# Attention scores of a decoder layer issued one projection later

## The chip, the cores and the metric

One Trainium2 chip, all 8 of its cores, no traffic between them. Core 2b + h computes half h (2,048 tokens) of sequence b. The metric is device microseconds of the slowest core, median of 3 runs.

## The reference

One layer on x of shape (4, 4096, 1024), float32. Cut to the branch that the change touches:

```python
h = rmsnorm(x, g_mix)
z = h @ w_in
rq, rk, rv, rg, aq, ak, av, gl = jnp.split(z, IN_OFFSETS, axis=-1)
ret_branch = (jax.nn.silu(rg) * rmsnorm(retention_chunkwise(rq, rk, rv))) @ w_ret_out
# per head group g: (window, dilation) = (128,1), (512,4), (2048,16); 4 heads of 128
aq, ak = rotate(rmsnorm(aq)), rotate(rmsnorm(ak))
# strided subsequences, blocks of 128 queries against own and previous block of keys
s = einsum('qd,kd->qk', aq, ak) * 128 ** -0.5     # masked by distance
o = softmax(s) @ av                               # groups merged by their denominators
x = x + (gate_r * ret_branch + gate_a * (o @ w_att_out)) @ w_o
x = x + square(relu(rmsnorm(x, g_mlp) @ w_up)) @ w_down
return x + sigmoid(rmsnorm(x, g_ple) @ w_ple_gate) * (p @ w_ple_proj)
```

## The kernel before

Each engine has its own program, and semaphores join them. The order of the work on every engine is one list, `SEQ`: events with planned times, sorted once, and each engine picks from it those that are its own. The attention stage runs from about 320 to 703 us of the span, after the retention stage and ahead of the gates, in steps of one key block: K and V are projected (8 matmuls each), and in an "own" step Q too; 48 steps have a Q, 16 in each of the groups with dilation 16, 4 and 1, in this order. K and Q go through two multiplies (VectorE, `ab`), an addition (GpSimd, `add`), squares for the norm (ScalarE, `sq`), a logarithm and an exponential (ScalarE, `ln`), for Q a scaling (VectorE, `sc`), and a transposing DMA (`dt`) into `sb_kst` and `sb_qT`. The scores `S` of block q wait for these two; then follow the exponential `ex` (ScalarE), in the first two groups a mask `mk` (VectorE), the product with the values `U` (TensorE), and `ut` (VectorE). `S` of a block stands two steps behind its Q, and `S` and the four events behind it are planned at fixed distances from one time `s`.

Of the kernel before, what the change touches and what calls it, by code (L numbers as in the profile page):

```python
# [14 lines left out]
NT = 16  # L15
# [3 lines left out]
ATT_SCALE = 128.0 ** -0.5  # L19
GROUPS = ((2, 16), (1, 4), (0, 1))  # L20
NT2 = 2 * NT
LAG = 9.4
LAG_DT = 5.0
STEP_OWN = 6.9
STEP_PRE = 3.9
# [158 lines left out]
class Att:  # L184


    def __init__(self):
        self.steps = []
        n = q = 0
        at = 0.0  # L190
        ev = []
        for gi, (g, d) in enumerate(GROUPS):
            span = 128 * d
            for r in range(d):
                if g == 2 and 2 <= r < 14:
                    ev += [(at, "w_second", r - 2)]
                if g == 0:
                    ev += [(at + 3.5 + 6.1 * n, *(("w_tro", n + 6) if n < 2 else ("w_part", n - 2))) for n in range(18)]
                for j in range(-1, TOK // span):
                    own = j >= 0  # L200
                    m = len(self.steps)
                    st = dict(g=g, gi=gi, d=d, base=TOK + j * span + r, own=own, q=q if own else None, nk=n)
                    ev += [(at, "zk", m), (at + 1.8, "zv", m), (at + 3.6, "vc", m), (at - 12.0, "tab", m), (at - 2.75, "tb", m),
                           (at + (8.0 if own else 4.35), "ln", m)]
                    ev += self.item(n, at + 1.75)
                    n += 1
                    if own:
                        st["nq"] = n
                        e = at + 5.4
                        ev += [(at + 3.6, "zq", m)]  # L210
                        ev += self.item(n, e)
                        n += 1
                        s = e + (LAG + 1.6 if q < 3 * NT - 1 else 7.0)
                        ev += [(s, "S", q), (s + 0.5, "ex", q), (s + (4.5 if g else 3.4), "U", q), (s + (5.1 if g else 4.0), "ut", q)]
                        if g:
                            ev += [(s + 1.8, "mk", q)]
                        if q == 2 * NT - 3:
                            ev += [(s + 3.0, "am", 0)]
                        if g == 1:
                            ev += [(s - 5.0, "ut_in", q)]  # L220
                        if g == 0:
                            ev += [(s - (14.0 if j == 0 else 7.5), "mg_in", j), (s + 4.5, "ob", j), (s + 7.6, "ob_st", j)]
                            if 8 <= j < 12:
                                ev += [(at + 1.75 + LAG_DT + 0.01, "oT_part", j - 8)]
                        q += 1
                        at += STEP_OWN
                    else:
                        at += STEP_PRE
                    self.steps.append(st)
            self.steps[-1]["last"] = True  # L230
            if gi == 0:
                ev += [(at + 0.1 + 6.8 * n, "w_third", n) for n in range(12)] + [(at + 81.7 + 6.8 * n, "w_tro", n) for n in range(6)]
            if gi == 2:
                ev += [(e - 1.85, "w_g67", 0), (e + 1.8, "w_g67", 1), (s + 0.6, "w_next", 2)]
        self.end = at
        ev += [(s + 0.51, "sig_set", 0), (e + 0.2, "k_turn", m), (e + 5.9, "q_turn", q - 1)]
        self.e_last = e
        self.item_step = {}
        for m, st in enumerate(self.steps):
            self.item_step[st["nk"]] = m  # L240
            if st["own"]:
                self.item_step[st["nq"]] = m
        self.events = ev
        self.n = n
# [2049 lines left out]
```

## Time and profile before

| | before |
|---|---|
| median of 3 runs (lowest to highest) | 1467.01 us (1464.98 to 1470.31) |
| the profiled execution's own time | 1466.67 us |
| its span, slowest of 8 cores (all: 1457.6 to 1465.6) | 1465.6 us |
| TensorE busy | 1410.4 us (96%) |
| VectorE, ScalarE, GpSimd busy | 671.7, 629.8, 737.3 us |
| 550 to 600 us (attention): TensorE, ScalarE, VectorE, GpSimd busy | 44.81, 37.32, 33.74, 35.84 of 50 us |
| the same window: granted clock, DMA share | 1.00, 0.95 |
| 750 to 800 us (gates): TensorE busy | 50.00 of 50 us |

A busy share near 1 with short idle gaps means that only the gaps can be removed; "idle before <- releaser" and the view of waits tell how long each gap was and what ended it. Here the other engines are busy for 67 to 75% of the attention stage, and for much less behind it.

### The profile page before, as it was taken

To read this page: it belongs to the slowest core of one execution; us is meant where nothing else is said; L and a number is where in the kernel's file an instruction comes from. 1 tells how busy PE (TensorE), PEld (TensorE's weight loads), DVE (VectorE), ACT (ScalarE), POOL (GpSimd) and SP (SyncE) were. 2 spreads that over 40 slices of the span, in tenths; PEclk is the share of its full clock that TensorE was granted. 3 is DMA by queue.
4 is the path that set the end of the run, shared out by engine and by line. 5 is a ranking of instruction groups with operands and counts; after the bars stand their busy time and mean duration, and the time that the engine had idled before them with its cause. 6 is when DMAs were issued, how large, how long until landed. Compare 5 with 4: busy or idle time off the path is not lost.

```text
span 1465.6 us, 26303 instructions; the slowest of 8 cores (1457.6 to 1465.6 us)
## 1 busy us (share of the span) xinstructions
PE 1410.4 (96%) x7308; PEld 704.2 (48%) x7308; DVE 671.7 (46%) x1043; ACT 629.8 (43%) x2170; POOL 737.3 (50%) x753
## 2 busy tenths in 40 slices
PE   4999999999999899899999999999999999999998
PEld 1445554556665455444444444444444444444443
DVE  3646787565666677666323333302302302302554
ACT  4844444467777788677322222231031031033222
POOL 3747777767767677676312212363063063065454
PEclk9999999999999999999999999999999999999999
DMA  9994465936556988989951221779033033002444
GB/s 258 221 185 98 87 123 123 136 81 122 124 110 128 165 173 160 173 156 161 153 126 49 46 66 43 131 128 144 0 58 58 1 58 58 1 15 39 124 120 123
DMA packets 239485, 158.44 MB, mean 108 GB/s; under 512 B 159600, under 2 KB 217072, under 8 KB 239344
## 3 DMA queue, kind: packets, MB, share of 16 engines
q1 hardware_dynamic: 194800, 108.88, 32.3%
q0 software_dynamic: 44544, 47.88, 24.0%
q8 instruction: 64, 1.05, 0.3%
q14 instruction: 77, 0.63, 0.1%
HBM read 148.09 MB, written 19.14 MB: 114 GB/s over the span
## 4 chain that ended last, share of the span: by engine, by line
PE 84%; DMA 4%; DVE 3%; ACT 3%; issue 3%; POOL 2%; SPq 1%; ACTq 0%; DVEq 0%; POOLq 0%
PE pz L941 48%; PE ps L941 24%; PE pt L941 3%; DMA sb_qT<-sb_qkf 2%; PE po L941 2%; ACT sb_E L1463 1%; POOL sb_kf L1809 1%; DMA sb_wk<-w_in 1%; PE ps L1148 1%; PE po L1168 1%; DVE sb_qkf L1625 1%; ACT pz L1433 1%; DVE sb_tA L1612 1%; PE po L1169 1%; PE po L1010 0%
## 5 line engine op out<-in xcount | busy, mean ns | idle before, releaser
L941 PE MATMUL pz<-sb_wb,sb_hT_own 128*128 128x512 bf16 x1384 | 319.4, 379 | 2.4 <-ACT sb_v L1392 1.4
L1778 POOL TENSOR_TENSOR sb_aT<-sb_rl 128x512 bf16<-128x512 f32 x128 | 133.6, 1046 | 242.9 <-ACT sb_rl L1343 242.7
L941 PE MATMUL ps<-sb_wdn,sb_aT 128*128 128x512 bf16 x1024 | 223.6, 379 | 0.0
L941 PE MATMUL pz<-sb_actT,sb_wu 128*128 128x512 bf16 x1024 | 221.8, 379 | 0.9 <-ACT sb_rl L1343 0.9
L1343 ACT ACTIVATE sb_rl<-pz 128x512 f32<-128x512 f32 x128 | 76.4, 597 | 312.4 <-PE pz L941 308.3
L941 PEld LDWEIGHTS pz<-sb_wb,sb_hT_own 128*128 128x128 bf16 x1384 | 149.0, 111 | 128.2 <-issue 4.3
L1702 DVE TENSOR_TENSOR sb_x_t<-ps,sb_x_t 128x512 f32<-128x512 f32 x64 | 44.3, 692 | 264.1 <-PE ps L941 264.1
L941 PEld LDWEIGHTS pz<-sb_actT,sb_wu 128*128 128x128 bf16 x1024 | 100.1, 98 | 121.9 <-issue 1.3
L941 PEld LDWEIGHTS ps<-sb_wdn,sb_aT 128*128 128x128 bf16 x1024 | 100.2, 98 | 120.8
L1899 POOL TENSOR_TENSOR sb_qkf<-sb_tA,sb_tB 128x512 bf16<-128x512 f32 x69 | 98.1, 1422 | 74.6 <-DVE sb_tB L1614 71.5
L1463 ACT ACTIVATE sb_E<-ps,sb_rsK 128x128 bf16<-128x128 f32 x384 | 104.5, 383 | 40.8 <-PE ps L1148 40.8
L1475 ACT ACTIVATE sb_gr<-pz,sb_bgT 128x512 f32<-128x512 f32 x63 | 43.2, 687 | 170.7 <-PE pz L941 170.6
L1433 ACT ACTIVATE pz<-pz 128x128 f32<-128x128 f32 x352 | 97.5, 291 | 33.4 <-DVE sb_tB L1614 33.4
L941 PE MATMUL pz<-sb_hT_own,sb_Wg 128*128 128x512 bf16 x488 | 110.4, 379 | 0.3 <-ACT sb_gr L1475 0.3
L1679 DVE TENSOR_TENSOR sb_m<-ps,sb_gr 128x512 f32<-128x512 f32 x63 | 43.3, 691 | 107.6 <-PE ps L941 102.9
L941 PE MATMUL pz<-sb_wb,sb_hT_pre 128*128 128x512 bf16 x376 | 89.1, 384 | 2.2 <-ACT sb_hT_pre L1369 1.4
L1612 DVE TENSOR_TENSOR sb_tA<-pz,sb_cg 128x512 f32<-128x512 f32 x88 | 60.3, 686 | 60.0 <-PE pz L941 31.3
L1884 POOL TENSOR_TENSOR sb_cg<-sb_tab,sb_gs 128x256 f32<-128x256 f32 (+1 forms) x69 | 85.2, 1235 | 0.3 <-POOL sb_gs L1877 0.2
L1899 POOL TENSOR_TENSOR sb_tA<-sb_tA,sb_tB 128x512 f32<-128x512 f32 x48 | 61.0, 1270 | 40.9 <-DVE sb_tB L1614 40.7
L941 PEld LDWEIGHTS pz<-sb_hT_own,sb_Wg 128*128 128x128 bf16 x488 | 47.7, 98 | 58.1 <-issue 0.8
L1433 ACT ACTIVATION_READ_ACCUMULATOR pz<-pz 128x1 f32 x352 | 74.3, 211 | 0.0
L1702 DVE TENSOR_TENSOR sb_x_own_rows<-ps,sb_x_own_rows 128x512 f32<-128x512 f32 x64 | 44.3, 692 | 63.2 <-PE ps L941 63.2
(220 smaller groups left out, 2163.4 us busy)
## 6 DMA issues: line engine op xcount, KB each, us to landing
sb_tab<-atabs SPq DMA_DIRECT2D x69, 128.0 KB, 3.9
scr_att<-sb_ut SPq DMA_DIRECT2D x32, 264.0 KB, 3.2
sb_wb<-w_in POOLq DMA_DIRECT2D x8, 1024.0 KB, 22.1
sb_xt<-x_own SPq DMA_DIRECT2D x16, 512.0 KB, 3.9
sb_wu<-w_up POOLq DMA_DIRECT2D x8, 1024.0 KB, 15.2
sb_wdn<-w_down POOLq DMA_DIRECT2D x8, 1024.0 KB, 19.6
y<-sb_ot SPq DMA_DIRECT2D x15, 512.0 KB, 3.0
sb_wb<-w_in POOLq DMA_DIRECT2D x24, 256.0 KB, 5.0
```

The costliest lines, as they stand in the source:

```text
L941: ins = pe.matmul(out, l, r, start=(i == 0), stop=(i == n - 1))
L1148: ins = pe.matmul(k.ps[pr][:, c0:c0 + 128], k.kst[(m - 1 + kk) % KR][:, h * 128:(h + 1) * 128], k.qT[i % 3][:, h * 128:(h + 1) * 128], sta ...
L1343: act.activation(out=k.rl1[u % 2][:], in_=k.pz[u % 3][:], func=AF.Relu).then_inc(k.e_rl, 1)
L1433: ins = act.activation(out=k.zb[Z_BANK[i]][:, hs], in_=k.zb[Z_BANK[i]][:, hs], func=AF.Square, accum_out=k.ss4[m % 3][:, w + h:w + h + 1])
L1463: ins = act.activation(out=k.E[i % 3][:, pr * 512 + c0:pr * 512 + c0 + 128], in_=k.ps[pr][:, c0:c0 + 128], func=AF.Exp, scale=k.rsK[(m - 1 ...
L1475: act.activation(out=k.gr[n % 4][:], in_=k.zb[3] if n == 2 else k.pz[which][:], func=AF.Sigmoid, bias=k.bgT[:, which * 8 + i % 8:which * 8 ...
L1612: dve.tensor_tensor(out=hv(k.tA[i % 3][:], 4, 128), in0=hv(z, 4, 128), in1=cg[:, 0:128].unsqueeze(1).to_broadcast([128, 4, 128]), op=ALU.mult)
L1679: dve.tensor_tensor(out=(k.m1, k.m2)[which][:], in0=bank[:], in1=k.gr[n % 4][:], op=ALU.mult).then_inc(k.g_m2, 1)
L1702: dve.tensor_tensor(out=xh, in0=quarters(k.ps[hf][:]), in1=xh, op=ALU.add).then_inc(k.e_x, 1)
L1778: pool.tensor_tensor(out=k.aT[:, j, tg * 512:(tg + 1) * 512], in0=k.rl1[u % 2][:], in1=k.rl1[u % 2][:], op=ALU.mult).then_inc(k.e_aT, 1)
L1884: pool.tensor_tensor(out=k.cg[i % 3][:, 0:n * 256].rearrange("p (n f) -> p n f", n=n), in0=k.tab[i % 3][:].unsqueeze(1).to_broadcast([128, ...
L1899: pool.tensor_tensor(out=out[:], in0=k.tA[i % 3][:], in1=k.tB[i % 3][:], op=ALU.add).then_inc(k.b_add, 1)
```

## The change

The planned time `s` of a block's scores and of all that follows them (exponential, mask, product with the values, its copy) is 1.8 us later, one projection. On TensorE an own step of the dilation-4 group was K, U, V, S, Q and is K, V, U, Q, S; of the dilation-1 group K, V, S, Q, U, and is K, U, V, Q, S. The last two blocks keep their planned times.

```diff
-LAG = 9.4
+LAG = 11.2
...
                         e = at + 5.4
                         ev += [(at + 3.6, "zq", m)]
                         ev += self.item(n, e)
                         n += 1
-                        s = e + (LAG + 1.6 if q < 3 * NT - 1 else 7.0)
+                        s = e + (LAG + 1.6 if q < 3 * NT - 2 else 11.0 if q < 3 * NT - 1 else 7.0)
                         ev += [(s, "S", q), (s + 0.5, "ex", q), (s + (4.5 if g else 3.4), "U", q), (s + (5.1 if g else 4.0), "ut", q)]
                         if g:
                             ev += [(s + 1.8, "mk", q)]
```

The other engines' lists are re-sorted by it too. In an own step of the dilation-4 group ScalarE had `ln`, `ex`, `sq` of K, copy of V, `sq` of Q, and has `ln`, `sq` of K, copy of V, `ex`, `sq` of Q. VectorE had `ut`, `ab` of K, `sc`, `mk`, `ab` of Q, and has `ab` of K, `ut`, `sc`, `ab` of Q, `mk`.

## Rows read from the trace of the kernel before

**Rows 1.** Waits of TensorE, 350 to 705 us: total, times, longest (us).

```profile
PE ps L1148 <- DMA sb_qT<-sb_qkf: 6.8, 6, 2.6
PE ps L1143 <- DMA sb_qT<-sb_qkf: 3.9, 2, 3.4
```

**Rows 2.** Timeline of TensorE: start, us, instructions, idle before and releaser.

```profile
494.52 0.61 PE L1148 MATMUL ps<-sb_qT,sb_kst 128*128 128x128 bf16 x8 [2.59 <-DMA sb_qT<-sb_qkf]
```

**Rows 3.** Timeline of all engines, 582 to 604 us.

```profile
584.26 0.69 DVE L1612 TENSOR_TENSOR sb_tA<-pz,sb_cg 128x512 f32<-128x512 f32 x1 [1.06 <-POOL sb_qkf L1899]
...
584.38 2.18 ACT L1463 ACTIVATE sb_E<-ps,sb_rsK 128x128 bf16<-128x128 f32 x8
...
586.66 1.16 DVE L1638 TENSOR_TENSOR sb_E<-sb_E,sb_msk 128x1024 bf16<-128x1024 bf16 x1 [1.11 <-ACT sb_E L1463]
...
588.53 5.34 PE L941 MATMUL pz<-sb_wb,sb_hT_own 128*128 128x512 bf16 x24
...
597.29 0.38 PE L1143 MATMUL ps<-sb_am,sb_ident 128*128 128x512 bf16 x1 [3.42 <-DMA sb_qT<-sb_qkf]
```

## The prediction

> TensorE bounds the kernel, and in the attention stage at full clock it is idle mostly where a block's scores wait for the transposed Q: 6.8 us in 6 waits and 3.9 us in 2 more, 10.7 us on this core [rows 1]. The change adds and removes no work. It puts one more projection in front of the scores; 24 matmuls of three projections take 5.34 us, so one is about 1.75 us [rows 3]. Each such wait should shrink by up to that.
>
> The two longest waits are 2.59 us [rows 2] and 3.42 us [rows 3]; they keep 0.85 and 1.65 us. The other six, 4.7 us together, should vanish. At best 8.2 us go. All of it lies on the path, as TensorE's queue sets the end and the stages behind are full.
>
> Not all of it will come. Q's own way to its transpose gets later too: the exponential (2.18 us [rows 3]) now stands directly ahead of Q's squares on ScalarE, and in the dilation-4 group the copy of the product waits for a U that is itself one projection later, and stands ahead of Q's scaling on VectorE. Against that, the mask no longer stands ahead of Q's multiplies. Distances from S to U stay as they were, so waits on the exponentials should stay. I take off a third of the 8.2 us and expect 5 us: 1462 us.
>
> The strongest way to a slower kernel is a ring across two engines in the masked groups: the mask (1.16) now stands ahead of K's two multiplies (0.69 each), whose squares stand ahead of the next exponential (2.18) [rows 3]; these four are 4.7 us already, and with squares and the copy of V between them the ring may pass the step of about 6.2 us, and TensorE waits some 0.5 us in every step of two groups: 1474 us.
>
> I expect 1462 us, 8 times in 10 between 1454 and 1470. Chances: faster by over 0.3% 0.52, within 0.3% 0.35, slower 0.13.

## The result and the profile after

The change made the kernel slower.

| | before | after |
|---|---|---|
| median (lowest to highest), 6 runs each | 1465.8 us (1462.56 to 1470.31) | 1483.82 us (1480.64 to 1549.41) |
| ratio, 95% interval | | 1.0114 (1.0093 to 1.0136) |
| the profiled execution: its time, span of the slowest core | 1466.67, 1465.6 us | 1484.6, 1483.6 us |
| TensorE, VectorE, ScalarE, GpSimd busy | 1410.4, 671.7, 629.8, 737.3 us | 1405.4, 702.6, 627.8, 730.3 us |

One run of after, 1549.41 us, had the cores of one die at a lower clock; the ratios, and the medians of the experiments, leave such runs out.

VectorE does the same 1,043 instructions and is busy for 31 us longer. The span divides well at the starts of the scores (the first matmul of each of the 48 blocks), read from TensorE's timeline of each core. Medians over the eight cores, in us:

| stretch | before | after | difference |
|---|---|---|---|
| span's start to the scores of block 1 | 312.0 | 313.6 | +1.6 |
| block 1 to 17 (dilation 16) | 157.8 | 168.2 | +10.4 |
| block 17 to 33 (dilation 4) | 122.4 | 120.1 | -2.3 |
| block 33 to 47 (dilation 1) | 97.3 | 101.2 | +3.9 |
| block 47 to 48 | 5.1 | 6.8 | +1.7 |
| block 48 to the end | 764.7 | 765.6 | +0.9 |

They add up to +16.2 us, about the measured 1.14%. The first is the shift itself, one projection. The same shift shortens the fourth stretch by one projection, as block 47 keeps its planned time and block 33 does not; what was lost there is so some 1.8 us (the shift in the plan) more than the +3.9 of the table. The largest, the dilation-16 group, came out at 168.1 to 168.3 us on every core, where before it was 156.1 to 159.1: a fixed pace, not chance.

TensorE's waits between 300 and 760 us, after, slowest core (total, times, longest):

```profile
PE po L1168 <- DVE sb_E L1638: 15.2, 22, 1.4
PE ps L1143 <- DMA sb_qT<-sb_qkf: 13.4, 5, 7.3
PE po L1168 <- ACT sb_E L1463: 3.6, 14, 0.5
PE ps L1148 <- DMA sb_qT<-sb_qkf: 1.5, 3, 1.0
```

The waits for the transposed Q [rows 1] did go from the scores of the masked groups (L1148: 6.8 to 1.5 us), but those of the last group (L1143) grew from 3.9 to 13.4 us here, and to 7.1 us on cores 0 and 3. As means of the eight cores, these waits were before and after: 1.2 and 0.2 us in the dilation-16 group, 6.0 and 1.3 in the dilation-4 group, 1.4 and 4.7 for blocks 33 to 46, and 0 and 4.3 for block 47. The new item is the first: the product with the values (L1168) waits for the mask, 15.2 us on cores 0 and 6 and 15.3 on core 3, where before it was 2.0, 2.8, 3.4 and 3.8 us on cores 0, 3, 6 and 5.

The same chain in both kernels, in the dilation-16 group. Timeline before, core 5 (start us, us):

```profile
373.58 0.61 PE L1148 MATMUL ps<-sb_qT,sb_kst 128*128 128x128 bf16 x8
...
374.17 2.18 ACT L1463 ACTIVATE sb_E<-ps,sb_rsK 128x128 bf16<-128x128 f32 x8 [0.51 <-PE ps L1148]
...
375.50 1.27 POOL L1899 TENSOR_TENSOR sb_tA<-sb_tA,sb_tB 128x512 f32<-128x512 f32 x1 [0.82 <-DVE sb_tB L1614]
...
376.45 0.88 DVE L1638 TENSOR_TENSOR sb_E<-sb_E,sb_mskf 128x1024 bf16<-128x1024 bf16 x1 [1.10 <-ACT sb_E L1463]
...
377.58 0.22 PE L1168 MATMUL po<-sb_vaug,sb_E 128*128 128x129 bf16 x1
```

Timeline after, core 6:

```profile
388.09 0.61 PE L1148 MATMUL ps<-sb_qT,sb_kst 128*128 128x128 bf16 x8
...
388.28 0.26 ACT L1433 ACTIVATE pz<-pz 128x128 f32<-128x128 f32 x1 [1.51 <-DVE sb_tB L1614]
...
389.39 2.16 ACT L1463 ACTIVATE sb_E<-ps,sb_rsK 128x128 bf16<-128x128 f32 x8
...
391.65 0.94 DVE L1638 TENSOR_TENSOR sb_E<-sb_E,sb_mskf 128x1024 bf16<-128x1024 bf16 x1 [1.87 <-ACT sb_E L1463]
...
392.85 0.22 PE L1168 MATMUL po<-sb_vaug,sb_E 128*128 128x129 bf16 x1 [0.69 <-DVE sb_E L1638]
```

Before, the exponentials start 0.59 us behind the scores, and from scores to U it is 377.58 - 373.58 = 4.00 us. That is 0.1 us more than TensorE spends on the scores and two projections: for block 20, where the mask took 0.69 us and was done early, U follows the scores [rows 2] after 498.42 - 494.52 = 3.90 us.

```profile
498.42 0.22 PE L1168 MATMUL po<-sb_vaug,sb_E 128*128 128x129 bf16 x1
```

So the chain of exponentials and mask had no room left before the change, and U already stood at its end: U starts 0.25 us behind the mask's end (376.45 + 0.88 = 377.33), in both kernels. After, ScalarE is at the four squares of Q (L1433, the first of them shown) when the scores come, the exponentials start 1.30 us behind them, the same way takes 4.76 us, and TensorE waits 0.69 us. Sixteen such waits are 11 us.

The last group after, core 6:

```profile
630.15 1.26 POOL L1899 TENSOR_TENSOR sb_qkf<-sb_tA,sb_tB 128x512 bf16<-128x512 f32 x1
630.19 1.77 DVE L1669 TENSOR_TENSOR sb_ob<-sb_mg,sb_rl 128x512 bf16<-128x512 f32 x1 [0.17 <-DVE sb_rl L1665]
...
631.37 1.71 POOL L1884 TENSOR_TENSOR sb_cg<-sb_tab,sb_gs 128x512 f32<-128x512 f32 x1
...
631.88 1.75 DVE L1625 TENSOR_TENSOR sb_qkf<-sb_tA,sb_rsK 128x512 bf16<-128x512 f32 x1
...
633.77 1.19 SPq L2129 DMA_TRANSPOSE sb_qT<-sb_qkf  x1
...
641.09 0.38 PE L1143 MATMUL ps<-sb_am,sb_ident 128*128 128x512 bf16 x1 [2.39 <-DMA sb_qT<-sb_qkf]
```

The division `sb_ob` and the scaling of Q took 0.84 and 0.68 us before. Here they start while GpSimd is at work, take twice as long, and the scaling ends late. From the issue of the transposing DMA to the time at which TensorE wants the result it is 641.09 - 2.39 - 633.77 = 4.9 us; before it was 639.53 - 633.90 = 5.6 us. The scores moved 1.8 us later in the plan, and the transpose ended up with 0.7 us less. This one took 7.1 us to land; the median of blocks 34 to 46 is 4.3 us (4.1 before), so that with 4.9 us of lead the slower ones are waited for.

The end of the stage, core 3. Before:

```profile
685.31 1.17 SPq L2129 DMA_TRANSPOSE sb_qT<-sb_qkf  x1
...
690.88 1.46 PE L1186 MATMUL pz<-sb_hT_own,sb_Wg 128*128 128x512 bf16 x6
```

After:

```profile
691.97 1.45 POOL L1742 DMA_DIRECT2D sb_Wg<-w_in  x2
...
693.31 1.58 SPq L2129 DMA_TRANSPOSE sb_qT<-sb_qkf  x1
...
699.88 0.58 PE L1143 MATMUL ps<-sb_am,sb_ident 128*128 128x512 bf16 x1 [3.88 <-DMA sb_qT<-sb_qkf]
...
701.54 2.76 PE L1186 MATMUL pz<-sb_hT_own,sb_Wg 128*128 128x512 bf16 x6
```

Block 47 waits 3.88 us for its transposed Q, where before it waited for none. That wait ends the stretch from block 33 to 47. Behind it the same six matmuls take 2.76 us in place of 1.46: the granted clock is 0.50 from 699 to 703 us, and was 1.00 before. This is what lengthens the step from block 47 to 48.

### The profile page after: what moved, and what is told of

Same layout as the page of the kernel before. It is cut to its first block, busy times and chain, and to the rows that moved or that the text cites. A ratio compares the mean times of both kernels' runs of the same rounds, so it can differ in the third digit from the quotient of the medians.

```text
span 1483.6 us, 26161 instructions; the slowest of 8 cores (1471.9 to 1483.6 us)
## 1 busy us (share of the span) xinstructions
PE 1405.4 (95%) x7166; PEld 705.5 (48%) x7308; DVE 702.6 (47%) x1043; ACT 627.8 (42%) x2170; POOL 730.3 (49%) x753
## 4 chain that ended last, share of the span: by engine, by line
PE 75%; ACT 6%; DMA 5%; DVE 5%; issue 4%; POOL 2%; SPq 1%; DVEq 0%; ACTq 0%; POOLq 0%
PE pz L941 42%; PE ps L941 23%; ACT sb_E L1463 4%; DMA sb_qT<-sb_qkf 3%; PE pt L941 3%; PE po L941 2%; DMA sb_wu<-w_up 2%; POOL sb_kf L1809 2%; DVE sb_E L1638 1%; ACT pz L1433 1%; DVE sb_tA L1612 1%; DMA sb_wk<-w_in 1%; PE po L1168 1%; DVE sb_tB L1614 1%; PE ps L1148 1%
## 5 line engine op out<-in xcount | busy, mean ns | idle before, releaser
L941 PE MATMUL pz<-sb_wb,sb_hT_own 128*128 128x512 bf16 x1348 | 314.8, 379 | 4.6 <-ACT sb_v L1392 1.5
L1899 POOL TENSOR_TENSOR sb_qkf<-sb_tA,sb_tB 128x512 bf16<-128x512 f32 x69 | 89.3, 1295 | 89.4 <-DVE sb_tB L1614 88.8
L1433 ACT ACTIVATE pz<-pz 128x128 f32<-128x128 f32 x352 | 94.6, 273 | 58.5 <-DVE sb_tB L1614 58.0
L1433 ACT ACTIVATION_READ_ACCUMULATOR pz<-pz 128x1 f32 x352 | 68.5, 195 | 0.0
```

The lines of the kernel that those rows point to most:

```text
L941: ins = pe.matmul(out, l, r, start=(i == 0), stop=(i == n - 1))
L1433: ins = act.activation(out=k.zb[Z_BANK[i]][:, hs], in_=k.zb[Z_BANK[i]][:, hs], func=AF.Square, accum_out=k.ss4[m % 3][:, w + h:w + h + 1])
L1899: pool.tensor_tensor(out=out[:], in0=k.tA[i % 3][:], in1=k.tB[i % 3][:], op=ALU.add).then_inc(k.b_add, 1)
```

## The experiments

All are timed against runs of the kernel before on the same chip. The expectations give 163.6 and 153.5 us for the dilation-16 group, counted from block 2 to block 18; from block 1 to 17 these are 168.2 and 157.8 us. Their 95 and 98.5 to 106.9 us for the last group are counted from block 34 to block 48. Stretches below are medians of eight cores, in us; "runs" is how many stand behind the ratio.

| kernel | runs | ratio (95% interval) | 1 to 17 | 17 to 33 | 33 to 47 | of it 33 to 46 | 47 to 48 |
|---|---|---|---|---|---|---|---|
| before | | | 157.8 | 122.4 | 97.3 | 91.3 | 5.1 |
| the change | 5 | 1.0114 (1.0093 to 1.0136) | 168.2 | 120.1 | 101.2 | 93.8 | 6.8 |
| ex_ahead | 2 | 1.0219 (1.0172 to 1.0266) | 168.8 | 138.2 | 103.6 | 95.2 | 6.8 |
| ob_behind | 5 | 1.0060 (1.0037 to 1.0083) | 168.2 | 120.9 | 98.5 | 90.2 | 7.4 |
| both | 4 | 1.0192 (1.0165 to 1.0219) | 168.8 | 138.5 | 99.2 | 90.2 | 6.8 |
| late4 | 9 | 1.0001 (0.9983 to 1.0018) | 160.2 | 123.3 | 97.9 | 91.9 | 5.1 |
| u_later | 9 | 1.0028 (1.0011 to 1.0045) | 155.2 | 122.5 | 102.8 | 93.9 | 6.6 |
| mask_cut | 9 | 1.0033 (1.0016 to 1.0049) | 160.8 | 117.7 | 102.2 | 94.2 | 6.9 |

### Exponentials ahead of the squares again (ex_ahead)

```diff
-(s + 0.5, "ex", q)
+(s + (-1.3 if g else 0.5), "ex", q)
```

> The whole change, but in the two masked groups the exponentials keep their old place in ScalarE's list, ahead of the squares. Theory A (the late exponentials are the loss in the dilation-16 group): the scores of the 1st and of the 17th block stand 163.6 us apart with the change and will stand 153.5 us apart again; waits of TensorE on the mask go from 15.2 us to under 4 us; the kernel comes to about 1472 us from 1483.8. Rival (the mask's new place on VectorE, ahead of K's multiplies, or the deeper lag itself, holds TensorE): VectorE's list is untouched here, so both stay, 163 us and 1482 us or more.

Theory A fell in this form. The kernel took 1502.73 us, the middle of two runs (1501.71 and 1503.75), and the dilation-16 group kept its pace. Timeline of core 3:

```profile
388.75 0.61 PE L1148 MATMUL ps<-sb_qT,sb_kst 128*128 128x128 bf16 x8
...
389.35 2.17 ACT L1463 ACTIVATE sb_E<-ps,sb_rsK 128x128 bf16<-128x128 f32 x8 [1.90 <-PE ps L1148]
...
391.43 1.26 POOL L1899 TENSOR_TENSOR sb_qkf<-sb_tA,sb_tB 128x512 bf16<-128x512 f32 x1
391.62 1.62 DVE L1638 TENSOR_TENSOR sb_E<-sb_E,sb_mskf 128x1024 bf16<-128x1024 bf16 x1 [1.17 <-ACT sb_E L1463]
...
393.50 0.22 PE L1168 MATMUL po<-sb_vaug,sb_E 128*128 128x129 bf16 x1 [0.66 <-DVE sb_E L1638]
```

The exponentials are on time again, 0.60 us behind the scores. But now the mask meets an addition of GpSimd that began 0.19 us ahead of it, and takes 1.62 us in place of 0.94. From scores to U it is 4.75 us, as with the change (4.76). So neither the squares nor the mask alone is the cause; what counts is the length of the chain.

The dilation-4 group lost 18 us. Its waits (480 to 610 us, core 3):

```profile
PE pz L941 <- ACT pz L1433: 13.5, 8, 1.7
PE pt L941 <- ACT pt L1433: 6.8, 4, 1.7
```

Projections wait for banks that the squares have yet to read. The squares of K now stand behind exponentials that wait for scores which TensorE issues one projection later: the order that fitted the old place of the scores does not fit the new one.

### The division behind Q's scaling (ob_behind)

```diff
-(s + 4.5, "ob", j)
+(s + (5.5 if q < 3 * NT - 2 else 4.5), "ob", j)
```

> The whole change, but in the last group the division by the denominators (sb_ob) stands behind Q's scaling on VectorE, not ahead of it. Theory B (in the last group sb_ob and the scaling of Q run beside GpSimd and take 1.77 and 1.75 us in place of 0.84 and 0.68, so that the transposes start late): Q's scaling comes back to about 0.7 us, waits for sb_qT in the last group fall from 7 to 13 us to under 3 us, and the 33rd to the last but one block take 95 us again in place of 98.5 to 106.9; the kernel comes to about 1478 us. Rival (the transposes are slow because the DMA queues are full there, whenever they start): waits stay at 7 us or more and the time at 1483 us.

1479.25 us. Timeline of core 3:

```profile
627.66 0.69 DVE L1625 TENSOR_TENSOR sb_qkf<-sb_tA,sb_rsK 128x512 bf16<-128x512 f32 x1
...
628.49 1.18 SPq L2129 DMA_TRANSPOSE sb_qT<-sb_qkf  x1
628.61 1.41 DVE L1669 TENSOR_TENSOR sb_ob<-sb_mg,sb_rl 128x512 bf16<-128x512 f32 x1 [0.17 <-DVE sb_rl L1665]
```

The scaling takes 0.69 us, and its transpose is issued at 628.49 us; the scores that use it start at 636.36 us without a wait, 7.9 us later in place of 4.9. Blocks 33 to 46 take 90.2 us, 3.6 less than with the change and 1.1 less than before, and no core waits for the transposed Q of a block from 34 to 46. Theory B holds for these blocks. It does not hold for the end: block 47 waits 4.5 us for its transposed Q on core 3 (5.1 as mean of the cores), blocks 33 to 47 take 98.5 us, and from block 34 to 48 it is 99.1 us, not the 95 expected.

### Both edits (both)

> Both of these together. If A and B are the whole loss and the later scores do cut the waits for the transposed Q in the dilation-4 group, the kernel ends at 1461 to 1465 us, at or a little under the kernel before. If a third cause is left, it stays above 1470 us.

1498.73 us: far above 1470. Blocks 33 to 47 take 4.4 us less than in ex_ahead, and the loss of the exponentials' old place stays. It settles nothing more.

### Later scores in the dilation-4 group alone (late4)

```diff
-(LAG + 1.6 if q < 3 * NT - 2 else ...)
+(LAG + 1.6 if g == 1 else 11.0 if q < 3 * NT - 2 else ...)
```

> Scores are one projection later in the dilation-4 group alone, all else as before. Theory: this group holds nearly all waits for the transposed Q of the masked groups, gains 1 to 5 us on them and loses part of it to waits on the mask: the kernel ends at 1461 to 1465 us. Rival (the ring of mask, K's multiplies, squares and exponentials holds the later scores in this group): 16 blocks lose some 0.5 us each, 1472 us or more.

1470.08 us against 1469.84 us of before: neither the gain nor the loss. The group took 123.3 us against 122.4 of before, although the shift, which ends with the group, moves 1.8 us of it into the stretch ahead (160.2 in place of 157.8). As means of the cores its waits for the transposed Q fell from 6.0 to 3.7 us, and those on the mask grew from 1.5 to 3.7 us. Core 3 still waited 6.3 us for the transposed Q between 480 and 610 us, and 3.9 us for the mask.

### U one projection later too (u_later)

```diff
-(s + (4.5 if g else 3.4), "U", q), (s + (5.1 if g else 4.0), "ut", q)
+(s + (6.3 if g else 3.4), "U", q), (s + (6.9 if g else 4.0), "ut", q)
-ev += [(s - 5.0, "ut_in", q)]
+ev += [(s - 3.4, "ut_in", q)]
```

> The whole change, and in the two masked groups the product with the values (U) and the copy behind it are also one projection later, so that three projections stand between scores and U where there were two. The load of the partial sums is planned 1.6 us later, so that it stays behind the stores it waits for. Theory (the chain scores, exponentials, mask, U was as long as the two projections between, and the change lengthened it by 0.7 us per block): TensorE's waits on the mask fall from 15 us to under 2 us, the dilation-16 group takes 153 us again in place of 163.6, and the kernel comes to about 1473 us. Rival (the deeper lag itself, by full rings of buffers or by ScalarE's load, sets the 10.2 us per block): the dilation-16 group stays at 163 us and the kernel above 1480 us, with the waits moved to another place.

1472.67 us. The dilation-16 group takes 155.2 us, 13.0 less than with the change and 2.6 less than before. Timeline of core 3:

```profile
381.86 0.61 PE L1148 MATMUL ps<-sb_qT,sb_kst 128*128 128x128 bf16 x8
...
383.16 2.15 ACT L1463 ACTIVATE sb_E<-ps,sb_rsK 128x128 bf16<-128x128 f32 x8
...
385.42 0.94 DVE L1638 TENSOR_TENSOR sb_E<-sb_E,sb_mskf 128x1024 bf16<-128x1024 bf16 x1 [1.86 <-ACT sb_E L1463]
...
387.50 0.22 PE L1168 MATMUL po<-sb_vaug,sb_E 128*128 128x129 bf16 x1
...
391.42 0.61 PE L1148 MATMUL ps<-sb_qT,sb_kst 128*128 128x128 bf16 x8
```

ScalarE's list is that of the change: the exponentials are again 1.30 us behind the scores, and the mask takes 0.94 us. Nothing in the chain is faster; U just does not want it before 387.50, and the scores follow each other after 9.56 us, where it was 10.44 with the change and 9.67 before. The deeper lag, the rings of buffers and the engines' load are thus not what held the group at its pace. The waits on the mask did not all go: as means of the cores they fell from 11.7 to 0.5 us in the dilation-16 group, but stayed at 4.6 us in the dilation-4 group (3.4 with the change, 1.5 before). What is left above the kernel before is in the last group, blocks 33 to 48. Its waits for the transposed Q are in the first of these lines, core 3, 300 to 740 us:

```profile
PE ps L1143 <- DMA sb_qT<-sb_qkf: 9.8, 5, 2.6
PE ps L1148 <- DMA sb_qT<-sb_qkf: 6.2, 5, 3.6
```

### The mask cut to an eighth (mask_cut)

```diff
-            e = hv(k.E[i % 3][:], 4, 256)
-            ... in1=mask_of(k, i)[:].unsqueeze(1).to_broadcast([128, 4, 256])
+            e = hv(k.E[i % 3][:], 4, 256)[:, :, 0:32]
+            ... in1=mask_of(k, i)[:, 0:32].unsqueeze(1).to_broadcast([128, 4, 32])
```

> The whole change, with every order kept, but VectorE's mask multiplies only 32 of each 256 columns, so that part of the computation is left out and the multiply takes about 0.15 us in place of 0.9. Theory (chain from scores to U too long by 0.7 us): with 0.7 us or more taken from the chain the waits on it fall to under 3 us in all, the dilation-16 group takes 153 to 155 us, and the kernel comes to about 1472 us. Rival (ScalarE's or VectorE's order behind the mask holds the group at 10.2 us per block): the group stays at 163 us.

1472.29 us. The dilation-16 group fell to 160.8 us, not to 155, and waits on the mask there to 4.0 us on core 3. The cut took less off the mask than was expected. Timeline of core 3:

```profile
384.37 0.61 PE L1148 MATMUL ps<-sb_qT,sb_kst 128*128 128x128 bf16 x8
...
387.04 1.27 POOL L1899 TENSOR_TENSOR sb_qkf<-sb_tA,sb_tB 128x512 bf16<-128x512 f32 x1
387.92 0.47 DVE L1638 TENSOR_TENSOR sb_E<-sb_E,sb_mskf 128x128 bf16<-128x128 bf16 x1 [1.86 <-ACT sb_E L1463]
...
388.65 0.22 PE L1168 MATMUL po<-sb_vaug,sb_E 128*128 128x129 bf16 x1 [0.21 <-DVE sb_E L1638]
```

The small mask took 0.47 us, not 0.15, and ended at 388.39, just behind GpSimd's addition (387.04 + 1.27 = 388.31). From scores to U it is 388.65 - 384.37 = 4.28 us, 0.48 less than with the change, and the wait lost as much (0.69 to 0.21). Sixteen times that is 7.7 us; the group gained 7.4.

## Why the prediction was wrong

The prediction was 1462 us, with 1454 to 1470 as its range; the kernel took 1483.82 us.

**The main cause: the chain from a block's scores to its product with the values (U).** TensorE gives out the scores, does two projections, and then wants the exponentials, masked by VectorE, for the product. In the dilation-16 group the scores and two projections take 3.90 us of TensorE, and the chain beside them took 4.00 us before the change: it had no room, and TensorE already lost 0.1 us a block to it. With the change it takes 4.76 us and TensorE waits 0.69 us in nearly every block: the group takes 168.2 us in place of 157.8 (+10.4 us), the largest part of the loss. With the product one projection later as well, and ScalarE's order and the mask's duration left as the change has them, the blocks of this group followed each other after 9.56 us in place of 10.44 (9.67 before), the group took 155.2 us and the kernel 1472.67 us, 1.0028 times the time of before in place of 1.0114. That shows that the chain's length against the room for it is the loss there.

**The step that failed.** The prediction said: distances from scores to U stay as they were, so waits on the exponentials should stay. The distance on TensorE stayed two projections. The chain beside it did not stay. The same re-sorting put Q's squares in front of the exponentials on ScalarE, which then started 1.30 us behind the scores and not 0.59. The prediction looked at ScalarE's new order for the dilation-4 group alone, and there asked only what now stands behind the exponentials (Q's squares); what stands in front of them costs TensorE 0.7 us a block in the dilation-16 group. And it never checked how much room the chain had: the trace of before shows none.

**Is it ScalarE's order alone?** No. With the exponentials put back ahead of the squares they started 0.60 us behind the scores, but the mask met an addition of GpSimd and took 1.62 us in place of 0.94, the chain 4.75 us, and the group 168.8 us. That the mask's duration counts one for one was shown by cutting it to 0.47 us: the wait fell from 0.69 to 0.21 us, and the group to 160.8 us.

**The expected gain.** The waits for the transposed Q were to fall by up to 8.2 us, of which about 5 were counted (a third off would leave 5.5). In the two masked groups (dilation 16 and 4) this came true: as means of the eight cores these waits fell from 7.2 to 1.5 us. But in the dilation-4 group the waits on the mask grew from 1.5 to 3.4 us, and the group gained 2.3 us; with later scores in that group alone, waits for Q fell by 2.3 us, those on the mask grew by 2.2, and the kernel came to 1.0001 times the time of before.

In the dilation-1 group the sign was wrong: these waits grew from 1.4 to 9.0 us. Two places account for it. The later scores and all behind them moved the division by the denominators to just ahead of Q's scaling on VectorE, and both onto GpSimd's instructions: 1.77 and 1.75 us in place of 0.84 and 0.68. The transposing DMAs were issued 4.9 us ahead of their use in place of 5.8 (medians of blocks 34 to 46), land after 4.3 us at the median and up to 7.1, and blocks 33 to 46 took 93.8 us in place of 91.3. With the division put behind the scaling the lead was 7.8 us, no block from 34 to 46 waited, and they took 90.2 us. The prediction saw that such a copy could stand ahead of Q's scaling, but in the dilation-4 group; in the last group, where it happened, it was not looked for.

**The end of the stage.** The other place is block 47, whose scores keep their planned time: they waited 4.3 us for the transposed Q (mean of the cores) where before they waited for nothing, and the step from block 47 to 48 behind it took 6.8 us in place of 5.1, as TensorE came out of the wait at the lower clock (on core 3 six matmuls took 2.76 us at a granted clock of 0.50 and 1.46 us at 1.00). The prediction has neither term. Before, this transpose was issued 0.9 us ahead of two weight loads and landed after 2.4 to 3.1 us; with the change the loads are issued ahead of it, and it lands after 6.1 to 10.6 us. So it is in every trace taken: in the six kernels with the last group's scores later it landed after 5.7 to 11.2 us on all 48 cores, behind at least one such load, in the two without after 2.4 to 4.1 us. That the loads slow it is argued from these times; no run moved the loads alone, so it stays open.

**The rival that the prediction named** was right in its outcome, a wait on the mask of some 0.5 us per block of the masked groups (15.1 us in 32 blocks, mean of the cores), and wrong in its ring for the dilation-16 group. It had the mask hold K's multiplies on VectorE, and through them the next exponentials. With U later the mask keeps that place, and the blocks of the dilation-16 group follow each other after 9.56 us, with one wait of 0.4 us on the mask in that group on core 3. In the dilation-4 group 4.6 us of waits on the mask stayed with U later; what holds it there was not tested.

## What to carry to other kernels

Where a group of events is moved together, the distances on the engine that was looked at stay, but each other engine's list is re-sorted around them: list for each engine what now stands in front of the moved instruction, and add up the chain between the two ends again. Compare that chain with the time the bounding engine needs between the same ends before changing anything: 4.00 against 3.90 us means that any 0.1 us added anywhere is paid in every block. Waits of 0.1 us stand in no line of the view of waits; the time between the two ends, against a block where the chain is early, shows them. To give an input more lead, moving its consumer is not enough if what produces it shares a queue with work that moves along; the lead is read from issue to use in the trace after.

## What the runs showed of the hardware

**A VectorE instruction with both inputs in SBUF was held up by a GpSimd instruction under way.** Durations of the same instruction, grouped by how long the GpSimd instruction that was already running had left (one core of each kernel; "put back" is the change with the exponentials put back ahead of the squares):

| VectorE instruction | nothing running | 0.3 us left | 0.4 us left | 1.1 us left | 1.2 us left |
|---|---|---|---|---|---|
| mask, 128x1024 bf16 | 0.69 (x9, before) | 0.87 (x13, before) | 0.94 (x13, after) | 1.63 (x13, put back) | |
| scaling of Q, 128x512 | 0.68 (x32, before) | | | | 1.76 (x14, after) |
| division `sb_ob`, 128x512 | 0.69 (x5, after) | 0.84 (x11, before) | | | 1.76 (x11, after) |

The held-up instructions took about 0.55 us more than GpSimd had left. Five of them, in the traces of before and put back, met the next GpSimd instruction as well and took 2.03 to 2.93 us. It goes the other way round too: where the scaling of Q began 0.29 us ahead, a GpSimd addition took 1.52 us in place of 1.27. But being first did not always help: in four cases the scaling of Q, started 0.08 to 0.23 us ahead of GpSimd, took 1.92 to 2.06 us, and a mask before, started 0.03 us ahead, 1.87 us. The multiplies that read one input from PSUM took 0.67 to 0.69 us wherever they stood. The Trainium skill, page "SBUF — State Buffer", section "Who interferes with whom", has this as an exclusive lock on a shared pair of ports, which whoever issues first has for its whole instruction while the other blocks. This case's traces agree, 0.68 against 1.76 us, but for those near ties, where the start times do not show which was issued first; they agree also with its statement that an instruction with at most one input in SBUF does not contend. The 31 us that the change added to VectorE's busy time (702.6 against 671.7 us, the same instructions) are the scaling of Q (+17.0 us), the division (+9.7) and the masks (+4.3), the instructions of the table, which last longer for what GpSimd had left. A busy share cannot tell such waiting from work.

**A long wait costs clock as well.** On the slowest core, after, the scores of block 47 waited 7.3 us for the transposed Q, until 710.13 us. The granted clock was 0.74 from 700 to 710 us, 0.75 from 710 to 720 and 1.00 again from 720 on; from 710 to 714 us it was 0.50. The step from block 47 to 48 took 7.53 us there and 5.14 us before on every core, with the same matmuls in it. The windows (length, PE busy, PEld, DVE, ACT, POOL, clock, DMA share, GB/s):

```profile
700.00:710.00 10.00, 2.30 (x21) 1.31 (x19) 2.75 (x6) 3.79 (x18) 2.37 (x3) 0.74 1.30 161
710.00:720.00 10.00, 8.97 (x50) 4.76 (x52) 0.54 (x2) 3.72 (x15) 0.74 (x1) 0.75 0.16 47
720.00:730.00 10.00, 9.64 (x51) 4.49 (x50) 5.74 (x12) 4.74 (x9) 6.66 (x8) 1.00 0.84 131
```

A share between the two levels of 1.2 and 2.4 GHz means that the clock was at the lower one for part of the window.
